# First key products regrouped by halves, value turn placed earlier, four output banks

## The chip, the cores and the metric

The program runs on the eight cores of one Trainium2 chip. Each core computes 74 frames of its own, with no exchange between cores; all eight read the same weights from memory, each into its own on-chip buffers. The metric is the time on the device of the slowest core, in microseconds (us). The kernel before took 666.52 us, the median of three runs (644.66 to 706.05).

## The reference

One layer of a streaming encoder, for 512 prompt frames (seven cores) and 64 new frames of a running stream with 1024 cached frames (the eighth core):

```python
mod = silu(c) @ w_ada + b_ada ; shift, scale, gate = split(mod, 3)
h = rmsnorm(x, norm_g) * (1 + scale) + shift
z = h @ w_in                                   # 2048 x 12296
q, k, v, f_logit, g_a, glu_in, g_b, m_a, m_b = split(z)
q, k = rmsnorm(q), rmsnorm(k)                  # 8 heads of 128
logf = log_sigmoid(f_logit + b_f)
attn = softmax(q k^T * scale + F_q - F_k, causal) @ v     # F = cumsum(logf)
y_a = attn * silu(g_a)
u = lin * sigmoid(gate_)                       # from glu_in
cv = silu(layernorm(depthwise_conv31(u)))
y_b = cv * silu(g_b)
merged = sigmoid(m_a) * (y_a @ w_oa) + sigmoid(m_b) * (y_b @ w_ob)
x = x + gate * (merged @ w_out)
```

It returns x, k, v, logf and the last 30 convolution inputs of both groups. Everything is fp32.

## The kernel before

**Number format.** Every fp32 product is made of three products in the format fp32r: ScalarE (ACT) rounds a weight piece to its upper half `w_hi` (L704), VectorE (DVE) subtracts to get the lower half `w_lo` (L923), and the same is done with the activations (`h_hi`, `h_lo`). TensorE (PE) then adds hi x hi, hi x lo and lo x hi in PSUM. The weights of the modulation (`ada`) and of the output gate (`gate`) are used as they are, without halves.

**The weight stream.** `make_plan` (L90) writes a list STREAM of 338 pieces of 128 x 1024 (512 KB; the pieces `kv0` have 448 KB). SyncE (SP) loads them in that order (L564) into `w_raw`, a ring of 12 slots: piece n is loaded once piece n-12 has been used (L566), and SP stands still until then. In the first stage, steps 0 to 79, there are eight groups of eight `ada` pieces (L1230); each group gives shift and scale of two of the 16 slices of the hidden dimension (rows to columns on PE, L1249; DVE L969 to L973; ACT L751 and L754), and behind it come the two `kv0` pieces of the slices of the group before. A `kv0` piece serves keys and values of heads 0 to 2 and the key of head 3, in seven PSUM banks at once (L1263, 21 products a slice). `KEYS_AT` says at which `ada` pieces of a group they stand in the stream. `forget_logits` (L1242) makes the logits of the forget gate. From `FIRST` (step 80) on the rest of `w_in` follows: chunks of 512 output columns in eight pieces (L1452, 24 products of 128 x 512 for four pieces), mixed with the keys and values of heads 3 to 7 in two pieces each (`kv`, L1433, 24 products a piece) and with the `gate` pieces; then the merge gates (`ma`, `mb`), the two branches (`pa`, `pb`, L1469) and the output (`out`, L1485, L1482).

**The order of everything else.** For the steps from 80 on, `make_plan` places each small stage (a turn, a norm, a score product) at a step of each engine's list, by the PE time that it reckons for each piece (`begins`, `follows`). Each engine runs its list in order: at step n PE multiplies piece n and then does its stages; ACT and DVE do their stages of step n and then prepare the halves of a piece 7 or 8 steps ahead (L902, L1185), so that a stage that waits holds up all halves behind it, and halves that wait for a load hold up the stages behind them.

**Values.** `turn("v", t)` turns the values of head t from feature-major to frame-major (PE, L1306), `v_tok` adds the cached ones (DVE, L1115); only after the turn may ACT copy the values of head t+3 out of bank B_KV into the same place (`keep_kv`, L828). All keys and values from head 3 on go through this one bank, so the next `kv` piece waits for that copy (L1429). `store_v` on SP (L594) writes the values out.

**The end of the first stage.** ACT and DVE wait until the last key product of all seven banks is done (L760, L1007) and then copy six banks out (L763, L1009); chunk `q` 0 reuses bank 0. **The output** has four column blocks j of 16 slices; they use banks 6 and 7 in turn (`B_F + j % 2`), and block 2 waits until DVE has read block 0 (L1478, L1179).

## Time and profile before

| | us |
|---|---|
| median of three runs | 666.52 |
| lowest, highest of them | 644.66, 706.05 |
| the profiled execution | 640.85 |
| its span, slowest core | 639.1 |
| spans of the eight cores | 631.2 to 639.1 |
| PE busy | 597.1 (93% of the span) |
| DVE busy | 468.6 (73%) |
| ACT busy | 364.9 (57%) |
| moved by DMA | 192.53 MB, mean 301 GB/s |

The span is what lies between the first and the last instruction of the slowest core; the profiled execution took 1.75 us more than that. A busy PE is one with a matmul under way, modelled ends included, so it is not PE at its peak. The share of DMA is the mean busy share of the core's 16 DMA engines.

### The profile page before, as it was taken

What the parts mean: (1) busy time and instruction counts of PE and PEld (TensorE: products, weight loads), DVE (VectorE), ACT (ScalarE), POOL (GpSimd) and SP (SyncE); (2) the same over time, 40 slices, a digit from 0 to 9 for tenths busy, and PEclk for the clock granted to TensorE, in tenths of its full rate; (3) what the DMA queues carried; (4) which work ended last, traced back from release to release, by engine and by line L of the source; (5) the groups of instructions that cost most, each with busy time, mean ns of one, the idle gap of its engine ahead of it and who ended that gap; (6) DMA issues with size and microseconds to landing.
All of it is one profiled execution on the core that took longest, in us unless ns stands there. A gap on an engine that the chain in (4) does not pass through costs nothing.

```text
span 639.1 us, 8573 instructions; the slowest of 8 cores (631.2 to 639.1 us)
## 1 busy us (share of the span) xinstructions
PE 597.1 (93%) x3170; PEld 402.6 (63%) x3170; DVE 468.6 (73%) x495; ACT 364.9 (57%) x465; POOL 178.8 (28%) x147
## 2 busy tenths in 40 slices
PE   6469999999999799999999999999999899899987
PEld 4136666666677577776777777776566566555553
DVE  2533333436778938599999979978899599788894
ACT  4432332337557536665572584754976997677762
POOL 3000000000000000079999905999980000000000
PEclk9669999999999799999999999999999999999999
DMA  8999999999999689999997998978999999999993
GB/s 223 312 337 312 337 335 316 340 331 317 302 314 297 229 232 319 287 304 304 292 322 233 315 332 283 320 274 243 300 316 332 342 305 325 316 336 338 319 349 109
DMA packets 58941, 192.53 MB, mean 301 GB/s; under 512 B 10144, under 2 KB 11552, under 8 KB 58313
## 3 DMA queue, kind: packets, MB, share of 16 engines
q1 hardware_dynamic: 58900, 191.99, 93.3%
q8 instruction: 25, 0.41, 0.3%
q14 instruction: 16, 0.13, 0.1%
HBM read 190.62 MB, written 1.34 MB: 300 GB/s over the span
## 4 chain that ended last, share of the span: by engine, by line
PE 70%; DMA 18%; DVE 7%; ACT 2%; issue 1%; SPq 1%; DVEq 0%; ACTq 0%
PE ps L1452 26%; PE ps L1433 16%; DMA w_raw<-in_w 16%; PE ps L1263 9%; DVE w_lo L923 5%; PE ps L1485 3%; PE ps L1469 3%; PE ps L1230 3%; DMA x_t<-in_x 3%; PE ps L1381 2%; PE ps L1362 2%; ACT w_hi L704 1%; SPq L564 1%; PE ps L1369 1%; PE ps L1359 1%
## 5 line engine op out<-in xcount | busy, mean ns | idle before, releaser
L923 DVE TENSOR_TENSOR w_lo<-w_raw,w_hi 128x1024 fp32r<-128x1024 f32 (+1 forms) x240 | 314.5, 1340 | 93.2 <-ACT w_hi L704 92.0
L704 ACT ACTIVATE w_hi<-w_raw 128x1024 fp32r<-128x1024 f32 (+1 forms) x240 | 245.3, 1048 | 160.8 <-DMA w_raw<-in_w 108.6
L687 POOL TENSOR_TENSOR taps<-ext,conv_w 128x296 f32<-128x296 f32 x62 | 80.8, 1304 | 297.6 <-DVE ext L1070 293.1
L1452 PE MATMUL ps<-w_hi,h_hi 128*74 128x512 f32 (+1 forms) x288 | 114.8, 398 | 3.0 <-DVE w_lo L923 2.1
L1452 PE MATMUL ps<-w_lo,h_hi 128*74 128x512 f32 (+1 forms) x288 | 113.1, 393 | 0.0
L1452 PE MATMUL ps<-w_hi,h_lo 128*74 128x512 f32 (+1 forms) x288 | 112.9, 392 | 0.0
L693 POOL TENSOR_TENSOR acc<-taps,acc 128x296 f32<-128x296 f32 x58 | 89.5, 1543 | 0.0
L1433 PE MATMUL ps<-h_hi,w_hi 128*128 128x512 f32 x144 | 58.0, 403 | 4.6 <-ACT kv_raw L828 4.6
L1452 PEld LDWEIGHTS ps<-w_hi,h_hi 128*74 128x74 f32 (+1 forms) x288 | 42.8, 148 | 28.2 <-DVE w_lo L923 5.3
L1452 PEld LDWEIGHTS ps<-w_lo,h_hi 128*74 128x74 f32 (+1 forms) x288 | 42.7, 148 | 23.5
L1433 PE MATMUL ps<-h_lo,w_hi 128*128 128x512 f32 x144 | 57.0, 396 | 0.0
L1433 PE MATMUL ps<-h_hi,w_lo 128*128 128x512 f32 x144 | 56.9, 395 | 0.0
L1452 PEld LDWEIGHTS ps<-w_hi,h_lo 128*74 128x74 f32 (+1 forms) x288 | 42.8, 149 | 20.9
L1263 PE MATMUL ps<-h_hi,w_hi 128*128 128x512 f32 x112 | 47.8, 427 | 1.3 <-DVE w_lo L923 1.3
L935 DVE SCALAR_TENSOR_TENSOR gate_acc<-w_raw,c_silu,gate_acc 128x1024 f32<-128x1024 f32 x32 | 48.0, 1499 | 0.0
L1263 PE MATMUL ps<-h_lo,w_hi 128*128 128x512 f32 x112 | 44.7, 399 | 0.0
L1263 PE MATMUL ps<-h_hi,w_lo 128*128 128x512 f32 x112 | 44.5, 398 | 0.0
L1230 PE MATMUL ps<-w_raw,c_pad 128*32 128x256 f32 x512 | 37.2, 423 | 7.9 <-DMA w_raw<-in_w 6.8
L751 ACT ACTIVATE x_t<-x_t,shift_s,scale_c 128x448 f32<-128x448 f32 x16 | 12.1, 755 | 43.7 <-DVE scale_c L973 43.7
L1433 PEld LDWEIGHTS ps<-h_hi,w_hi 128*128 128x128 f32 x144 | 27.6, 192 | 10.6 <-issue 4.8
L1230 PEld LDWEIGHTS ps<-w_raw,c_pad 128*32 128x32 f32 x512 | 14.9, 118 | 28.4 <-DMA w_raw<-in_w 13.8
L1433 PEld LDWEIGHTS ps<-h_hi,w_lo 128*128 128x128 f32 x144 | 27.6, 192 | 6.0
(189 smaller groups left out, 731.3 us busy)
## 6 DMA issues: line engine op xcount, KB each, us to landing
w_raw<-in_w SPq DMA_DIRECT2D x322, 512.0 KB, 9.1
w_raw<-in_w_kv SPq DMA_DIRECT2D x16, 448.0 KB, 11.0
x_t<-in_x SPq DMA_DIRECT2D x4, 1024.0 KB, 11.8
past_v<-in_past_v SPq DMA_DIRECT2D x8, 320.0 KB, 6.6
past_k<-in_past_k SPq DMA_DIRECT2D x8, 288.0 KB, 8.8
past_v<-in_past_v SPq DMA_DIRECT2D x8, 256.0 KB, 7.6
past_k<-in_past_k SPq DMA_DIRECT2D x8, 224.0 KB, 8.3
x_own<-in_x_own SPq DMA_DIRECT2D x1, 512.0 KB
```

The source lines that it names most:

```text
L687: pool.tensor_tensor(taps[:, w % 2], ext[:, four, w:w + OWN], conv_w[:, four, w:w + 1].broadcast_to([P, HC, OWN]), ALU.mult).then_inc(conv ...
L693: pool.tensor_tensor(acc[:] if w < W else cv[:, four], taps[:, (w - 1) % 2], acc[:] if w > 1 else conv_w[:, four, W:W + 1].broadcast_to([P ...
L704: act.activation(w_hi[:, s % PARTS, 0:w], w_raw[:, n % RING, 0:w], ACT.Copy).then_inc(hi_ready, 1)
L923: dve.tensor_tensor(w_lo[:, n % RING, 0:w], w_raw[:, n % RING, 0:w], w_hi[:, s % PARTS, 0:w].bitcast(F32), ALU.subtract).then_inc(lo_ready, 1)
L935: dve.scalar_tensor_tensor(out=dst, in0=w_raw[:, n % RING], scalar=c_silu[:, k:k + 1], in1=dst, op0=ALU.mult, op1=ALU.add).then_inc(gate_s ...
L1230: mm = pe.matmul(ps[TC * j:TC * (j + 1), B_SS, 0:2 * P], c_pad[:, CK * q + j // 2], w_raw[:, n % RING, 2 * P * j:2 * P * (j + 1)], start=( ...
L1263: mm = pe.matmul(ps[:, j], w[:, P * j:P * (j + 1)], x[:, k], start=(k == 0 and m == 0), stop=(k == KT - 1 and m == 2))
L1362: mm = pe.matmul(ps[0:OWN, b, 0:n], qn[:, t], past_k[:, at - WIN:at - WIN + n] if at else kn[:], start=False, stop=True)
L1433: mm = pe.matmul(ps[:, B_KV], w[:, P * kk:P * (kk + 1)], x[:, k], start=(k == 0 and m == 0), stop=(k == KT - 1 and m == 2))
L1452: mm = pe.matmul(ps[0:WIN - first, chunk_bank(name, c)], x[:, k, first:WIN], w[:, CW * kk:CW * (kk + 1)], start=(k == 0 and m == 0), stop= ...
L1469: mm = pe.matmul(ps[0:OWN, 2 * (j % 2) + b], x[:, k], w[:, CW * kk:CW * (kk + 1)], start=(k == 0 and m == 0), stop=(k == H - 1 and m == 2))
L1485: mm = pe.matmul(ps[0:OWN, B_F + j % 2], x[:, k], w[:, CW * kk:CW * (kk + 1)], start=(k == 0 and m == 0), stop=(k == KT - 1 and m == 2))
```

## The change

Six things change.

1. In group 1 the two key pieces of slices 0 and 1 stand at positions 0 and 5 of the stream instead of 4 and 7 (`FIRST_KEYS_AT`).
2. For slice 0 the products are no longer made bank by bank in threes but in three sweeps: all of hi x hi, then all of w_lo x h_hi, then all of w_hi x h_lo (`keys_part`), and they open after two `ada` pieces of group 1; slice 14 gets the same three sweeps. ACT and DVE make the weight halves for them ahead of the wait for the modulation.
3. The last key products signal each bank by itself (`keys_done`), and the six copies wait for their own bank.
4. `VALUES_AT = 8`: the turn of a head's values no longer waits for the head's scores, and for the three heads whose values are there from the start, not for its copy either. By the plan the turn of head 0 goes from step 106 to 88, of head 7 from 217 to 211, and `keep_kv` of the values of head 3 from step 108 to 102; `store_v` of heads 0 to 2 goes to steps 83, 89 and 95 from 92, 109 and 123, and `past_v_shared` of head 1 from 109 to 91.
5. The eight SiLU calls of the convolution branch are spread over four steps, two each, and `conv_high` comes one step later.
6. The output blocks use four banks (6, 7, 0, 1), and blocks 2 and 3 wait for the last merge instead of for DVE's reading of blocks 0 and 1.

```diff
@@ make_plan
-            if g and q in KEYS_AT:
-                stream.append(("kv0", g - 1, KEYS_AT.index(q)))
+            at = KEYS_AT if g > 1 else FIRST_KEYS_AT      # (4, 7) and (0, 5)
+            if g and q in at:
+                stream.append(("kv0", g - 1, at.index(q)))
...
-        at("sp", max(kept.get((t, 1), first), n), "store_v", t)
+        at("sp", max(kept[t, 1], n) if (t, 1) in kept else first + 3 + 6 * t, "store_v", t)
...
-        n = turn(max(begins(0, b), kept.get((t, 1), first), begins(5, d)), "v", t)
+        n = turn(max(kept.get((t, 1), first + VALUES_AT), begins(5, d)), "v", t)
...
-    at("act", n, "ln_silu")
-    n = begins(4, n)
+    for i in range(H // 2):
+        at("act", n + i, "ln_silu", i)
+    n = begins(1, n + H // 2)
@@ output banks
+        def out_bank(j):
+            return B_F + j if j < 2 else j - 2
@@ ScalarE
             for g in range(GROUPS):
-                if g:
+                if g == 0:
+                    hi(WHERE["kv0", 0, 0])
+                    act.wait_ge(mod_ready, 1)
+                    hidden(0)
+                    hidden_high(0)
+                    hidden(1)
+                    hidden_high(1)
+                    continue
+                if g > 1:
                     hi(WHERE["kv0", g - 1, 0])
-                    hi(WHERE["kv0", g - 1, 1])
+                hi(WHERE["kv0", g - 1, 1])
+                if g == GROUPS - 1:
+                    hi(WHERE["kv0", g, 0])
                 act.wait_ge(mod_ready, g + 1)
...
-            act.wait_ge(w_used, multiplied(KV0_PIECES[-1]))
             act.wait_ge(xn_ready, KT)
             for h in range(HEADS0):
+                act.wait_ge(keys_done, 2 * h + 1)
                 act.activation(kv_raw[:, h, 0], ps[:, 2 * h], ACT.Copy).then_inc(k0_kept, 1)
@@ VectorE
+                elif g == 1:
+                    lo(WHERE["kv0", 0, 0])
+                    x_normed(2)
+                    forget_add(0)
+                    hidden_low(0)
+                    hidden_low(1)
+                    lo(WHERE["kv0", 0, 1])
...
+            lo(WHERE["kv0", GROUPS - 1, 0])
             forget_add(GROUPS - 1)
-            for i in range(2):
-                hidden_low(KT - 2 + i)
-                lo(WHERE["kv0", GROUPS - 1, i])
+            hidden_low(KT - 2)
+            hidden_low(KT - 1)
+            lo(WHERE["kv0", GROUPS - 1, 1])
@@ TensorE, first stage
+            def keys_part(k, high_w, high_x, banks):
+                n = WHERE["kv0", k // 2, k % 2]
+                if high_w and high_x:
+                    pe.wait_ge(hi_ready, SPLIT[n] + 1)
+                    pe.wait_ge(h_hi_ready, k + 1)
+                elif high_x:
+                    pe.wait_ge(lo_ready, SPLIT[n] + 1)
+                else:
+                    pe.wait_ge(h_lo_ready, k + 1)
+                w, x = w_hi[:, SPLIT[n] % PARTS] if high_w else w_lo[:, n % RING], h_hi if high_x else h_lo
+                for j in banks:
+                    mm = pe.matmul(ps[:, j], w[:, P * j:P * (j + 1)], x[:, k], start=(k == 0 and high_w and high_x), stop=False)
+                return mm
...
-                    if g == 1 and q == PIECES // 2 - 1:
+                    if g == 1 and q == 1:
+                        pe.wait_ge(g_ready, 2)
+                        keys_part(0, True, True, range(1, KV0))
                         forget_logits(0)
-                if g:
+                        keys_part(0, False, True, range(1, KV0))
+                        pe.wait_ge(f_added, 1)
+                        keys_part(0, True, True, range(1))
+                        keys_part(0, False, True, range(1))
+                        keys_part(0, True, False, range(KV0 // 2 + 1))
+                if g == 1:
+                    keys_part(0, True, False, range(KV0 // 2 + 1, KV0)).then_inc(w_used, 1)
...
-            for k in range(KT - 2, KT):
-                first_keys(k, range(KV0))
+            keys_part(KT - 2, True, True, range(KV0))
+            keys_part(KT - 2, False, True, range(KV0))
+            keys_part(KT - 2, True, False, range(KV0)).then_inc(w_used, 1)
+            first_keys(KT - 1, range(KV0))
@@ TensorE, output
                     if q == 0 and j >= 2:
-                        pe.wait_ge(y_mult, j - 1)
+                        pe.wait_ge(m_evac, 2 * KT // HC)
...
-                            mm = pe.matmul(ps[0:OWN, B_F + j % 2], x[:, k], w[:, CW * kk:CW * (kk + 1)],
+                            mm = pe.matmul(ps[0:OWN, out_bank(j)], x[:, k], w[:, CW * kk:CW * (kk + 1)],
```

Three places in the engines' lists show what moves. The first is SP's list at the start of the stream, behind the loads of the inputs: `in_w` are the pieces that are not `kv0`, `in_w_kv` the `kv0` pieces. Before:

```order
L564 DMA w_raw<-in_w 128x1024 x10
L564 DMA w_raw<-in_w_kv 128x896
L564 DMA w_raw<-in_w 128x1024 x3
L564 DMA w_raw<-in_w_kv 128x896
L564 DMA w_raw<-in_w 128x1024 x5
```

Now:

```order
L572 DMA w_raw<-in_w 128x1024 x6
L572 DMA w_raw<-in_w_kv 128x896
L572 DMA w_raw<-in_w 128x1024 x5
L572 DMA w_raw<-in_w_kv 128x896
L572 DMA w_raw<-in_w 128x1024 x7
```

Two pieces were loaded ahead of these rows. The first key piece was piece 12 of the stream and is piece 8; the second was piece 16 and is piece 14.

The second place is PE's list from the last `ada` pieces of group 0 (x32) to the end of group 1. The first rows of before, where the products of slice 0 open behind four `ada` pieces of the group, the last row here being the third product:

```order
L1249 MATMUL ps<-pick,mod_rows 128x2 x2
L1230 MATMUL ps<-w_raw,c_pad 32x256 x16
L1242 MATMUL ps<-x_t,wf_pad 32x256 x4
L1230 MATMUL ps<-w_raw,c_pad 32x256 x8
L1263 MATMUL ps<-h_hi,w_hi 128x512
L1263 MATMUL ps<-h_lo,w_hi 128x512
L1263 MATMUL ps<-h_hi,w_lo 128x512
```

Now, the whole of group 1:

```order
L1283 MATMUL ps<-pick,mod_rows 128x2 x2
L1264 MATMUL ps<-w_raw,c_pad 32x256 x8
L1312 MATMUL ps<-h_hi,w_hi 128x512 x6
L1276 MATMUL ps<-x_t,wf_pad 32x256 x4
L1312 MATMUL ps<-h_hi,w_lo 128x512 x6
L1312 MATMUL ps<-h_hi,w_hi 128x512
L1312 MATMUL ps<-h_hi,w_lo 128x512
L1312 MATMUL ps<-h_lo,w_hi 128x512 x4
L1264 MATMUL ps<-w_raw,c_pad 32x256 x24
L1312 MATMUL ps<-h_lo,w_hi 128x512 x3
```

Each `ada` piece is four such products (x8 are two pieces). The 21 products of slice 0 are the same in number; 18 of them now stand behind the second `ada` piece of group 1, the last three still behind its last.

The third place is ACT's list in chunk `gl` 0, steps 102 to 109, around the copy of the values of head 3 out of the one bank for keys and values (`kv_raw<-ps`). Before:

```order
L796 ACTIVATE qn<-ps,q_gs 128x296
L711 ACT_TABLE_LOAD
L843 ACTIVATE sq<-ps,eps_c 128x512
L845 ACTIVATE sq<-sq 128x512
L704 ACTIVATE w_hi<-w_raw 128x1024 x4
L828 ACTIVATE kv_raw<-ps 128x512
L704 ACTIVATE w_hi<-w_raw 128x1024
L853 ACTIVATE probs,stat_sum<-ps,stat_neg 74x1088
```

Now:

```order
L821 ACTIVATE qn<-ps,q_gs 128x296
L853 ACTIVATE kv_raw<-ps 128x512
L719 ACT_TABLE_LOAD
L868 ACTIVATE sq<-ps,eps_c 128x512
L870 ACTIVATE sq<-sq 128x512
L712 ACTIVATE w_hi<-w_raw 128x1024 x5
L878 ACTIVATE probs,stat_sum<-ps,stat_neg 74x1088
```

The copy stood behind four upper halves of weights, each of which waits for its load; now it stands ahead of them and of the table load.

## Rows read from the trace of the kernel before

**Rows 1.** The cores: span, mean granted TensorE clock.
```profile
core 2: 631.2 us, clock 0.977
core 3: 639.1 us, clock 0.974
```

**Rows 2.** Stretches of core 3; last columns: granted clock, DMA share, GB/s.
```profile
112.00:128.00 16.00, 15.62 (x130) 10.18 (x126) 6.87 (x13) 5.20 (x9) 0.00 (x0) 1.00 1.01 340
208.00:224.00 16.00, 11.37 (x41) 8.25 (x40) 14.40 (x16) 8.64 (x12) 0.00 (x0) 0.79 0.67 225
224.00:240.00 16.00, 16.00 (x78) 12.42 (x77) 6.08 (x6) 6.17 (x10) 0.00 (x0) 1.00 0.84 239
272.00:288.00 16.00, 16.00 (x82) 11.96 (x81) 15.82 (x16) 9.29 (x12) 11.75 (x11) 1.00 0.95 305
608.00:624.00 16.00, 13.99 (x61) 8.42 (x60) 14.62 (x15) 11.05 (x11) 0.00 (x0) 1.00 1.01 353
```

**Rows 3.** Chain of waits, core 3: start us, us, what.
```profile
153.68 9.84 PE ps L1263 x42
215.91 7.95 PE ps L1433 x24
229.30 5.44 PE ps L1433 x24
```

**Rows 4.** Waits of PE, core 3: total us, times, longest.
```profile
PE ps L1433 <- ACT kv_raw L828: 4.6, 1, 4.6
PE ps L1263 <- DVE w_lo L923: 1.3, 1, 1.3
PE ps L1452 <- ACT kv_raw L763: 0.8, 1, 0.8
PE ps L1485 <- DVE y_gated L1179: 2.0, 1, 2.0
```

**Rows 5.** Timeline, PE of core 2, step 108: start us, us, what, idle before.
```profile
212.77 0.47 PE L1433 MATMUL ps<-h_hi,w_hi 128*128 128x512 f32 x1 [2.44 <-ACT kv_raw L828]
```

**Rows 6.** Timeline of ACT, core 3, steps 102 to 108.
```profile
204.84 0.49 ACT L796 ACTIVATE qn<-ps,q_gs 128x296 f32<-128x296 f32 x1
214.23 1.06 ACT L704 ACTIVATE w_hi<-w_raw 128x1024 fp32r<-128x1024 f32 x1 [2.32 <-DMA w_raw<-in_w]
215.19 0.58 ACT L828 ACTIVATE kv_raw<-ps 128x512 f32<-128x512 f32 x1
```

**Rows 7.** Two-us stretches of core 3 in group 1.
```profile
44.00:46.00 2.00, 1.85 (x10) 0.95 (x11) 0.00 (x0) 0.00 (x0) 0.00 (x0) 0.50 0.91 277
50.00:52.00 2.00, 2.00 (x21) 0.96 (x20) 0.51 (x2) 0.00 (x0) 0.00 (x0) 1.00 1.02 305
```

**Rows 8.** Timeline of ACT, core 3, the first two key pieces.
```profile
40.68 0.95 ACT L704 ACTIVATE w_hi<-w_raw 128x896 fp32r<-128x896 f32 x1 [0.79 <-DMA w_raw<-in_w_kv]
46.91 0.95 ACT L704 ACTIVATE w_hi<-w_raw 128x896 fp32r<-128x896 f32 x1 [5.28 <-DMA w_raw<-in_w_kv]
```

**Rows 9.** Timeline of SP's issues, core 3.
```profile
40.34 14.22 SPq L564 DMA_DIRECT2D w_raw<-in_w  x3
54.60 0.76 SPq L564 DMA_DIRECT2D w_raw<-in_w_kv  x1
```

**Rows 10.** DMA issues: KB each, median us to landing.
```profile
logf_past<-in_logf_past SPq DMA_DIRECT2D x1, 32.0 KB, 2.9
c_in<-in_c SPq DMA_DIRECT2D x1, 8.0 KB, 1.6
```

**Rows 11.** Loads of w_raw issued from 24 to 60 us, core 3.
```profile
DMA to landing us min/median/max: 7.1/15.9/18.8
```

**Rows 12.** Convolution branch, core 3: Timeline of ACT.
```profile
504.12 2.83 ACT L885 ACTIVATE cv<-cv,ln_gb 128x74 f32<-128x74 f32 x8
```

**Rows 13.** Stretch of four us behind it, core 3.
```profile
512.00:516.00 4.00, 4.00 (x19) 2.46 (x18) 3.51 (x4) 3.97 (x6) 0.00 (x0) 1.00 0.81 285
```

**Rows 14.** Timeline of ACT near the end, core 3.
```profile
619.79 1.06 ACT L704 ACTIVATE w_hi<-w_raw 128x1024 fp32r<-128x1024 f32 x1 [1.37 <-PE ps L1485]
```

44 lines of the change are left out of this document (25 added, 19 removed).

## The prediction, made before the changed kernel was run

> **What bounds the kernel now.** I read the stretches of the span first [rows 2]. The program has three parts. Up to about 150 us the stream of weights is the bound: from 112 to 128 us the share of DMA is 1.01 at 340 GB/s, and the reader is to see that PE is busy without using its time, since the `ada` pieces come no faster. In the middle, 272 to 288 us, PE has 16.00 of 16 us and DMA 0.95 at 305 GB/s: TensorE is the bound, the stream following close behind. At the end, 608 to 624 us, DMA is at 1.01 again, 353 GB/s, and PE waits now and then. So a PE wait removed in the middle should shorten the whole; one removed at either end is worth something only where the stream stood still because of it. One stretch is out of line: from 208 to 224 us PE has 11.37 us at a mean granted clock of 0.79 and DMA a share of 0.67.
>
> The second view is the list of PE's waits [rows 4]. Its largest inner entry is L1433 waiting 4.6 us, once, for ACT's copy L828: the values of head 3 leave the one bank for later keys and values too late for the next key piece. ACT's timeline says why [rows 6]: qn is written at 204.84, but the copy stands behind upper halves, the last of them idle 2.32 us for its load, and starts at 215.19. The chain [rows 3] gives the second half of the price: the 24 products behind the wait take 7.95 us, the same 24 later take 5.44 us, because the clock had fallen.
>
> **The change part by part.**
>
> *Values' turn (4), by far the largest term.* The change puts the turn of head 0 eighteen steps earlier and the copy right behind qn, six steps earlier. At about 205.3 us its bank is complete (piece 101 is multiplied ahead of qn) and its source turned long ago. The 4.63 us of waiting (4.6 in [rows 4]) go, and with them the slow clock, 7.95 - 5.44 = 2.51 us [rows 3]. Sum 7.1 us. The queues passed: PE's four small products move and are not added. On DVE, v_tok moves to step 89, behind q_sums, which waits for the same chunk. On SP, three stores and one load of 256 KB come earlier; each later store waits for the one before to land, with six pieces between them, so I cost it at nothing; if that cover failed, SP would stand still for a few us with ten pieces in flight.
>
> Do these 7.1 us reach the end? The cores are an experiment of their own. Core 2 waits only 2.44 us at that place and starts its products at 212.77 with the fast clock (0.47 us for the first) [rows 5]; core 3 starts at 215.91 and loses another 2.51 us [rows 3]. After that piece they are 3.14 + 2.51 = 5.65 us apart; at the end they are 639.1 - 631.2 = 7.9 us apart [rows 1]. What was lost there was not won back. Hence I carry the gain in full.
>
> *Three sweeps for slice 14 and earlier weight halves (2).* PE waits 1.25 us (1.3 in [rows 4]) for w_lo before the 42 products at 153.68 [rows 3]. The upper halves of slice 14 are complete ahead of the last three products of slice 13, w_lo too, and h_lo is wanted only 14 products later. Gain 1.25 us. What is late next is the lower half of slice 15, one subtraction and 21 products later: covered.
>
> *A signal for each bank (3).* PE's wait of 0.78 us for the first copy L763 (0.8 in [rows 4]) goes: bank 0 is complete eighteen products before the last. Gain 0.78 us. Both lie where the stream no longer sets the time.
>
> *SiLU in pairs (5).* Eight calls hold ACT for 2.83 us [rows 12] and thereby all upper halves; in the four us behind it DMA has only 0.81 [rows 13]. The stream is the bound there, so the price of the block is the stream's lost time, 0.19 x 4 = 0.8 us at most. The work is only spread. I take half, 0.4 us; bounds 0 and 0.8.
>
> *Four output banks (6).* PE waits 2.0 us for DVE's y_gated, once [rows 4]; afterwards ACT waits 1.37 us for a slot [rows 14]. The stream is the bound there, so the whole 2.0 us is the upper bound, 0 the lower; I take 1.0, below ACT's 1.37, because the last load sets most of it.
>
> *First key pieces earlier (1, 2), a loss.* Piece 8 is now the first key piece. Its slot is free only when its last three products are done, behind the last `ada` piece of group 1, and load 20 waits for it, with all loads behind. Before it was piece 12, and load 24 waited: SP issued three loads in the 14.22 us from 40.34 to 54.60 [rows 9], with up to eleven pieces in flight. Landings: pieces 12 and 16 at 40.68 and 46.91 [rows 8], 1.56 us apiece. Piece 17, the group's last, lands at 48.5, piece 19 at 51.6. PE then needs an `ada` piece and three products, 1.3 us at the fast clock and about 2.1 at the slow one (the clock is 0.50 from 44 to 46 us and 1.00 from 50 to 52 [rows 7]; it may fall again, since PE has only single `ada` pieces meanwhile). The slot is free at 49.8 to 50.6, the issue comes 0.5 later. Then the queue must fill: the nearest rows are 1.6 us from issue to landing for 8 KB and 2.9 for 32 KB [rows 10], the far end 7.1, the shortest of a weight piece among others in flight [rows 11]. So the stream stands still for 50.3 + 1.6 - 51.6 = 0.3 us at best, 51.1 + 2.9 - 51.6 = 2.4 by the next row, and 51.1 + 7.1 - 1.56 - 51.6 = 5.0 at worst. I take 1.4, the middle of the first two: nothing else is in flight then, so the short rows are nearest. It counts in full, since the stream is the bound up to 150 us.
>
> The trace shows short transfers of 1.6 and 2.9 us on a core's idle queue [rows 10]. The Trainium skill, DMA: Bandwidth & Descriptors, Anatomy of one DMA, gives a fixed cost of about 2.0 us for each DMA, mostly the receipt of the last bytes. By that rule the hole would be about 51.1 + 2.0 - 51.6 = 1.5 us and the sum would come out 0.1 us higher; it speaks against placing a piece so that only two others are in flight.
>
> *Sum:* 4.63 + 2.51 + 1.25 + 0.78 + 0.4 + 1.0 = 10.6; less 1.4 = 9.2 us. The profiled execution took 640.85, so 631.7. That execution lies 3.8 us under the lowest of the three runs shown, 644.66, and 4% under their median of 666.52. With 9.2 us off the lowest it would be 635.5; between the two I name 634. By the same ratio (0.986) the median of 666.52 would be 657.
>
> **The rivals.**
>
> *The stream bounds the middle too.* The idle share of DMA in the two stretches from 208 to 240 us is (0.33 + 0.16) x 16 = 7.8 us. Removing a pause of 7.1 us takes that reserve, and afterwards the stream is at 0.95 [rows 2], so pieces may land late and PE waits for w_lo. For it: ACT already waited 2.32 us for a load [rows 6]. Against it: the halves are made seven or eight pieces ahead. If half of 7.1 is given back, 640.85 - 9.2 + 3.6 = 635.2, or 639 on the scale of the lowest run.
>
> *The copy stays late.* keep_kv also waits for the first store of values to have landed. If SP, standing at a full ring, issued it late, the pause would remain: 640.85 - 3.4 + 1.4 = 638.8. Against it: the store is planned at step 83, nineteen steps ahead.
>
> *Slower.* The weight stream is the bound from end to end, and the hole at 51 us decides. Then PE's waits in the middle are worth nothing, the hole counts 5.0, and the output banks and SiLU give 1.4 at most: 640.85 + 5.0 - 1.4 = 644.5, or 648 on the other scale. It decides as soon as the hole is larger than what is carried to the end of the gains. For it: shares of 1.01 in the first and last part; against it: 16.00 of 16 us of PE in the middle and the cores' comparison.
>
> *More than summed.* The 5.65 us of the cores became 7.9 at the end. If the gain grows in the same way, 2.3 us more, with no hole and the upper bounds (0.8 and 2.0): 640.85 - 12.0 - 2.3 = 626.6, 2.2% less.
>
> **How the numbers follow.** Forecast 0.56; more than summed 0.18; stream in the middle 0.14; copy late 0.06; slower 0.06. The predicted time is the forecast's, 634. The range goes from 626 (the largest gain) to 658, which takes in all rivals and 657, the forecast on the median shown. About 2% is what a measurement of this kernel can tell from no change, 12.8 us of 640.85. Faster by more than that needs the larger gain: 0.20. Slower by more needs a hole worse than my bound: 0.03. Within 2%: 0.77.
>
> **What would show it.** In the changed profile: no wait of PE for a kv_raw copy at the first product of piece 108, and all products of that piece in about 5.4 us; the stretch 208 to 224 us with PE at 16 and clock 1.00; no gap of PE near 152 and 163 us; between 48 and 56 us one stretch of two us with DMA clearly under 0.9, and everything from group 2 on later by that much; SP's load 20 issued near 51 us. The cores should lie closer together than 7.9 us. The prediction is wrong if the pause merely moves to another `kv` piece, if the hole is above 3 us, or if PE then waits for w_lo between 216 and 450 us.

## The result and the profile after

The changed kernel takes 640.32 us, the median of 20 runs (638.03 to 654.64). The kernel before, run in turn with it on the same chip, takes 643.46, also the median of 20. The ratio is 0.9954, with a 95% interval of 0.9941 to 0.9968: 3.0 us less, where 9.2 were forecast. By the bound of 2% it counts as no change. The profiled execution took 640.95 us.

The ratios here and below leave out executions in which one die ran at a lower clock; the medians and ranges contain them.

The cores of the changed kernel (span, mean granted clock) answer to [rows 1]:

```profile
core 3: 637.2 us, clock 0.975
core 6: 639.2 us, clock 0.975
core 7: 630.6 us, clock 0.983
```

They are 630.6 to 639.2 us, 8.6 apart, no closer than before. The slowest core is now 6, and the rows of this section are core 6's unless another is named.

To see where the time went I read the start of the same instructions in the timelines of all eight cores and took the mean. Each row is a place of the program on PE:

| place | before | after | difference |
|---|---|---|---|
| last `ada` piece of group 7 | 143.08 | 145.39 | +2.3 |
| first product of chunk q | 163.86 | 163.71 | -0.2 |
| scores of head 0 | 206.37 | 209.63 | +3.3 |
| first product of piece 108 | 214.80 | 214.75 | 0.0 |
| scores of head 1 | 239.91 | 237.74 | -2.2 |
| scores of head 7 | 440.13 | 438.54 | -1.6 |
| end of PE | 631.49 | 629.57 | -1.9 |

Three stories stand in this table. The first stage ends 2.3 us later. Between it and chunk q 2.5 us come back. Then the wait that stood at piece 108 is gone, but the scores of head 0, three steps ahead of it, start 3.3 us later, so that piece 108 begins when it began before. What remains is the clock behind it: on the mean core the 24 products of piece 108 took 7.7 us before and take 5.6 now.

**The hole in the stream.** Two-us stretches of core 6; the last three columns are granted clock, DMA share and GB/s:

```profile
48.00:50.00 2.00, 1.27 (x20) 0.29 (x12) 0.00 (x0) 0.00 (x0) 0.00 (x0) 1.00 0.79 295
50.00:52.00 2.00, 1.40 (x13) 0.85 (x13) 0.69 (x2) 0.00 (x0) 0.00 (x0) 1.00 0.34 135
52.00:54.00 2.00, 2.00 (x12) 1.74 (x11) 1.64 (x6) 0.64 (x1) 0.00 (x0) 1.00 0.04 16
54.00:56.00 2.00, 2.00 (x10) 1.68 (x9) 0.00 (x0) 2.00 (x6) 0.00 (x0) 1.00 0.49 176
```

From 52 to 54 us the 16 DMA engines move next to nothing. The idle shares are 0.42, 1.32, 1.92 and 1.02 us, 4.7 in all. SP's timeline, where x7 are seven issues in one row, and the line of its waits from 28 to 64 us say why:

```profile
29.42 23.55 SPq L572 DMA_DIRECT2D w_raw<-in_w  x7
53.01 0.43 SPq L572 DMA_DIRECT2D w_raw<-in_w_kv  x1
SPq L572 <- PE ps L1312: 16.2, 1, 16.2
```

The seven issues of the first row are not evenly spread. SP issued the fifth of them at 35.61 us; the sixth, load 20, goes into the slot of the first key piece, and SP stood 16.2 us for the last three products of slice 0 ahead of it. Its issue, and its row from the list of DMA issues, whose last number is the time in us from issue to landing:

```profile
52.16 0.33 SPq L572 DMA_DIRECT2D w_raw<-in_w  x1
w_raw<-in_w SPq DMA_DIRECT2D x1, 512.0 KB, 5.5
```

The chain of waits across the hole, in order of time:

```profile
32.39 18.17 DMA w_raw<-in_w
50.56 0.04 issue
50.60 0.64 PE ps L1264 x8
51.24 0.91 PE ps L1312 x3
53.49 1.70 SPq L572
55.23 9.41 DMA w_raw<-in_w
```

The group's last piece landed at 50.56 us, where I had 48.5; the piece and the three products then took 0.64 and 0.91 us, 1.55 where I had 1.3 for the fast clock. That piece was late on cores 3 and 6 alone (50.7 and 50.6 us); on the other six it landed at 48.0 to 48.8, as forecast, and load 20 was issued at 49.6 to 50.4. What all eight cores share is the time that load 20 then took to land: 3.4 to 5.9 us, where I had 1.6 or 2.9. Averaged over the cores the DMA share from 48 to 56 us is 0.67 where it was 1.00, which is 2.6 us of idle DMA, and the first stage ends 2.3 us later.

**Between 145 and 208 us.** The gaps of PE near 152 and 163 us are gone: from the last `ada` piece to chunk q every core takes 18.3 us where it took 20.8.

**The new wait.** PE's timeline and its list of waits show it (last in brackets: the idle time before the row):

```profile
204.09 0.42 PE L1370 MATMUL ps<-ident,nat 74*128 74x74 f32 x4
212.13 0.69 PE L1418 MATMUL ps<-g_rows,sel 128*74 128x512 f32 x3 [2.95 <-issue]
PE ps L1418 <- issue: 3.0, 1, 3.0
```

L1418 are the scores of head 0. They wait for `turn_read`, that is for ACT's reading of the turned queries, `qn`. The turn itself was done on PE at 204.09 us. "issue" only means that the profile names no releaser; ACT's timeline does (a table load and one small call between the second and the third row are left out):

```profile
203.04 1.06 ACT L712 ACTIVATE w_hi<-w_raw 128x1024 fp32r<-128x1024 f32 x1 [4.02 <-DMA w_raw<-in_w]
204.79 1.06 ACT L712 ACTIVATE w_hi<-w_raw 128x1024 fp32r<-128x1024 f32 x1 [0.68 <-DMA w_raw<-in_w]
208.65 1.06 ACT L712 ACTIVATE w_hi<-w_raw 128x1024 fp32r<-128x1024 f32 x1 [0.90 <-DMA w_raw<-in_w]
210.28 1.06 ACT L712 ACTIVATE w_hi<-w_raw 128x1024 fp32r<-128x1024 f32 x1 [0.57 <-DMA w_raw<-in_w]
211.24 0.49 ACT L821 ACTIVATE qn<-ps,q_gs 128x296 f32<-128x296 f32 x1
211.63 0.59 ACT L853 ACTIVATE kv_raw<-ps 128x512 f32<-128x512 f32 x1
```

`qn` stands behind upper halves, and each of these waits for its load: 4.02, 0.68, 0.90, 0.57 us. It is written at 211.24, on core 3 of before at 204.84 [rows 6]. The copy `kv_raw` follows at once, as the change meant it to, and nobody waits for it now. The same wait stands on all eight cores, 1.2 to 3.7 us. It is the old pause in another place: something that stands in ACT's order behind a load that comes late.

**The loads come late because the stream is at its limit here.** Stretches of core 6, to be read beside [rows 2]:

```profile
176.00:192.00 16.00, 16.00 (x79) 11.32 (x78) 11.77 (x14) 9.66 (x12) 0.00 (x0) 1.00 0.99 301
192.00:208.00 16.00, 16.00 (x78) 11.64 (x77) 12.59 (x14) 8.95 (x12) 0.00 (x0) 1.00 0.99 283
208.00:224.00 16.00, 13.05 (x58) 9.18 (x57) 12.26 (x14) 12.60 (x16) 0.00 (x0) 1.00 0.98 347
```

The third row has PE at 13.05 us and DMA at 0.98, where the row of before had 11.37 and 0.67. Before, the stream had a reserve only behind the pause. In the two rows ahead of it DMA is at 0.99, PE is at 16.00 of 16, and yet only 301 and 283 GB/s are moved; by 208 us the mean core has received 64.49 MB where it had 65.29. Nearly all of that difference is the hole's: from 48 to 56 us it received 1.75 MB where it had 2.51. The experiments show that this debt alone does not make the wait. The waits of SP in this stretch show two that were not there:

```profile
SPq L601 <- DVE v_tok L1149: 2.8, 1, 2.8
SPq L620 <- DVE kn L1136: 2.5, 1, 2.5
```

L601 is the load of `past_v` that was moved forward. SP stands 2.8 us for DVE's `v_tok` with the weight pieces behind it in its queue. Whether that matters is for the experiments; the wait for `kn` is there in kernels that lose nothing, too (g1 has 2.6 us of it).

### The profile page after: what moved, and what is told of

Read it like the earlier page. It is cut to its first block, busy times and chain, and to the rows that moved or that the text cites. A ratio compares the mean times of both kernels' runs of the same rounds, so it can differ in the third digit from the quotient of the medians.

```text
span 639.2 us, 8573 instructions; the slowest of 8 cores (630.6 to 639.2 us)
## 1 busy us (share of the span) xinstructions
PE 599.9 (94%) x3170; PEld 400.6 (63%) x3170; DVE 468.9 (73%) x495; ACT 366.2 (57%) x465; POOL 178.5 (28%) x147
## 4 chain that ended last, share of the span: by engine, by line
PE 68%; DMA 18%; DVE 5%; SPq 4%; ACT 2%; issue 2%; ACTq 0%; DVEq 0%
PE ps L1511 24%; DMA w_raw<-in_w 18%; PE ps L1492 14%; PE ps L1294 8%; PE ps L1528 5%; DVE w_lo L949 4%; PE ps L1544 4%; PE ps L1264 3%; PE ps L1421 2%; PE ps L1440 2%; SPq L628 2%; ACT w_hi L712 1%; SPq L572 1%; PE ps L1312 1%; PE ps L1418 1%
## 5 line engine op out<-in xcount | busy, mean ns | idle before, releaser
L701 POOL TENSOR_TENSOR acc<-taps,acc 128x296 f32<-128x296 f32 x58 | 88.1, 1519 | 0.0
L1492 PE MATMUL ps<-h_hi,w_hi 128*128 128x512 f32 x144 | 57.0, 396 | 0.0
L1492 PE MATMUL ps<-h_hi,w_lo 128*128 128x512 f32 x144 | 56.2, 390 | 0.0
L1492 PE MATMUL ps<-h_lo,w_hi 128*128 128x512 f32 x144 | 56.1, 389 | 0.0
L1294 PE MATMUL ps<-h_hi,w_hi 128*128 128x512 f32 x98 | 42.0, 429 | 0.0
L1294 PE MATMUL ps<-h_lo,w_hi 128*128 128x512 f32 x98 | 39.3, 401 | 0.0
L1294 PE MATMUL ps<-h_hi,w_lo 128*128 128x512 f32 x98 | 39.1, 399 | 0.0
```

The source lines that it names most:

```text
L701: pool.tensor_tensor(acc[:] if w < W else cv[:, four], taps[:, (w - 1) % 2], acc[:] if w > 1 else conv_w[:, four, W:W + 1].broadcast_to([P ...
L1294: mm = pe.matmul(ps[:, j], w[:, P * j:P * (j + 1)], x[:, k], start=False, stop=(k == KT - 1 and m == 2))
L1492: mm = pe.matmul(ps[:, B_KV], w[:, P * kk:P * (kk + 1)], x[:, k], start=(k == 0 and m == 0), stop=(k == KT - 1 and m == 2))
```

## The experiments

e1 to f4 ran on a chip where the kernel before takes 650.7 us; g, h and i ran where it takes 642.7, 641.7 and 642.2. Every ratio is against the kernel before on the same chip, and the names are: "ends" = the three sweeps of slice 14 and the signal for each bank; "values" = the values' turn (`VALUES_AT`) with the three stores and the load of `past_v` that move with it on SP.

The theories, as the expectations use them. **A:** the hole at 51 us makes the stream late, and this makes `qn` late. **B:** the stream is the bound from 80 pieces on in any case, so that what PE gains is given back as a wait for it. **C:** the stores and the load that were moved forward on SP hold the stream back. **D:** a PE that starts earlier stands idle longer, and the clock falls.

### Each part alone: e1, e2, e3

**e1**: the kernel before with the first key pieces at places 0 and 5 and slice 0 in sweeps, and nothing else of the change.

```diff
-            if g and q in KEYS_AT:
+            at = KEYS_AT if g > 1 else FIRST_KEYS_AT
+            if g and q in at:
...
+                        keys_part(0, True, True, range(1, KV0))
...
+                    keys_part(0, True, False, range(KV0 // 2 + 1, KV0)).then_inc(w_used, 1)
```

> The kernel before with only the first group changed: key pieces at positions 0 and 5 of group 1, slice 0 in three sweeps, halves ahead of the modulation. Theory A (the held slot opens a hole in the weight stream, and being a hole in a stream-bound stage it is paid to the end): share of DMA under 0.6 in some two-us stretches between 48 and 56 us, last ada piece 2 us later on the mean of the cores, whole kernel 1.5 to 4 us slower than before (ratio 1.002 to 1.006). Rival (the hole is filled again from the slack of the stream in the middle): the same hole, but ratio 0.999 to 1.001.

Measured: 652.11 us, ratio 1.0022 (0.9998 to 1.0045). The hole is there on this chip too, core 6, from 50 to 52 us:

```profile
50.00:52.00 2.00, 2.00 (x11) 1.72 (x12) 1.68 (x7) 0.00 (x0) 0.00 (x0) 1.00 0.36 135
```

The last `ada` piece starts at 147.98 us on the mean core; in e4 below, the same chip without the hole, at 145.85. This part brings nothing by itself and costs 1.4 us. That lies in theory A's range, but the interval takes in the rival's too.

**e2**: before with the values' turn and its SP moves alone.

```diff
-        n = turn(max(begins(0, b), kept.get((t, 1), first), begins(5, d)), "v", t)
+        n = turn(max(kept.get((t, 1), first + VALUES_AT), begins(5, d)), "v", t)
...
-        at("sp", max(kept.get((t, 1), first), n), "store_v", t)
+        at("sp", max(kept[t, 1], n) if (t, 1) in kept else first + 3 + 6 * t, "store_v", t)
```

> The kernel before with only the values' turn, its stores and its load placed earlier. Theory A (the new wait at the scores of head 0 comes from the hole in the stream): PE waits under 1 us at the scores of head 0, the wait at piece 108 is gone, 5 to 7 us gained (ratio 0.989 to 0.992). Theory B (the stream is itself the bound in steps 80 to 108, so the wait only moves from piece 108 to the next thing that stands on ACT behind late halves): 2 to 4 us of waiting at the scores of head 0, only the slow clock is won back, gain 1.5 to 3 us (ratio 0.995 to 0.998).

Measured: 645.22 us, ratio 0.9908 (0.9882 to 0.9934), 6.0 us less, twice what the whole change gives. The scores of head 0 already wait on all eight cores, 0.2 to 1.9 us. There is no hole in this kernel, so theory A cannot be the cause of that wait. The wait is shorter than theory B had it, and the gain is as large as theory A had it.

**e3**: before with the ends alone.

```diff
-            act.wait_ge(w_used, multiplied(KV0_PIECES[-1]))
             for h in range(HEADS0):
+                act.wait_ge(keys_done, 2 * h + 1)
...
-            for k in range(KT - 2, KT):
-                first_keys(k, range(KV0))
+            keys_part(KT - 2, True, True, range(KV0))
+            keys_part(KT - 2, False, True, range(KV0))
+            keys_part(KT - 2, True, False, range(KV0)).then_inc(w_used, 1)
+            first_keys(KT - 1, range(KV0))
```

> The kernel before with only the sweeps for slice 14 and the signal for each bank. PE starts chunk q 2.0 us earlier in any case. Theory A: these 2.0 us reach the end (ratio 0.996 to 0.998). Theory B: the stream bounds steps 80 to 108, so the wait at piece 108 grows by most of the 2.0 us and nothing is gained (ratio 0.999 to 1.001).

Measured: 650.3 us, ratio 0.9979 (0.9958 to 1.0000), 1.4 us less. From the last `ada` piece to chunk q every core takes 18.3 us, in e1 on the same chip 20.9, so the 2.5 us are won there. By piece 108 most of that is lost again: in e1 PE waits 4.3 us there on the mean core; in e3, on cores 0 to 3, it waits 4.8 us there and 1.6 us at the scores of head 0. That is what theory B said, with the scores as a second place of waiting. The ratio lies between the two theories and does not tell nothing from 2.7 us.

### The change without the hole: e4

```diff
-                        keys_part(0, True, False, range(KV0 // 2 + 1))
-                if g == 1:
-                    keys_part(0, True, False, range(KV0 // 2 + 1, KV0)).then_inc(w_used, 1)
+                        keys_part(0, True, False, range(KV0)).then_inc(w_used, 1)
```

The last three products of slice 0 move in front of the `ada` pieces, so that the slot is free at once.

> The changed kernel, but with the last three products of slice 0 in the block behind the second ada piece, so that the slot of the first key piece is free about 4 us earlier. The hole must be gone: share of DMA over 0.9 in the stretches from 48 to 56 us, last ada piece back at 143 us on the mean of the cores. Theory A: the wait at the scores of head 0 falls under 1 us and the kernel is 7 to 9 us faster than before (ratio 0.986 to 0.989). Theory B: the wait at the scores stays at 2 us or more; gain over before 4 to 5 us (ratio 0.992 to 0.994), about 2 us more than the changed kernel.

Measured: 648.49 us, ratio 0.9948 (0.9920 to 0.9976), the same as the change, and less gain than either theory had. The hole is gone, core 6:

```profile
48.00:56.00 8.00, 7.20 (x69) 4.89 (x62) 2.43 (x8) 2.87 (x6) 0.00 (x0) 1.00 1.01 316
```

But the wait of the scores is still there. Core 6 again, two stretches, two lines of SP's waits and one of PE's:

```profile
192.00:208.00 16.00, 15.38 (x70) 10.99 (x68) 12.44 (x14) 8.84 (x11) 0.00 (x0) 1.00 1.00 271
208.00:224.00 16.00, 11.65 (x41) 7.62 (x42) 11.95 (x13) 11.83 (x15) 0.00 (x0) 0.79 0.96 294
SPq L613 <- DVE v_tok L1171: 2.8, 1, 2.8
SPq L620 <- DMA out_v<-kv_raw: 1.5, 1, 1.5
PE ps L1452 <- ACT qn L838: 5.0, 1, 5.0
```

PE has 11.65 us at a clock of 0.79, nearly what the kernel before had there. On this core the profile names the releaser of the 5.0 us; by core the wait is 3.4 to 5.0. Theory A falls: the stream is not behind any more at 56 us, and `qn` is written as late as in the change, at 211.55 us. Two suspects stand in the rows: 271 GB/s at a share of 1.00, and SP standing still for `v_tok` and for the store before, with the weight pieces behind it.

### The moves on SP: f1, f2, f3, f4, g2, g3

**f1**: before with ends and values. **f2**: the same with the stores and the load back at their old places.

```diff
-        at("sp", max(kept[t, 1], n) if (t, 1) in kept else first + 3 + 6 * t, "store_v", t)
+        at("sp", max(first, n), "store_v", t)                       # t < 3
...
-        at("sp", n + 3, "past_v_shared", t + 1)
+        at("sp", max(begins(0, b), first) + 3, "past_v_shared", t + 1)   # t = 0
```

> The kernel before with the sweeps for slice 14, the signal for each bank and the values' turn with its stores and its load: both gains together, no hole, nothing else. Theory D (steps 80 to 108 are bound by the stream; the 2 us that PE starts earlier only lengthen its idle time at the scores of head 0 until the clock falls): chunk q starts 2.0 us earlier than with the values alone, yet piece 108 starts 1 to 2.5 us later, ratio 0.993 to 0.996, which is worse than the values alone (0.9908). Additive rival: ratio 0.987 to 0.990.

> As the last one, but the stores of the values and the load of the cached values stay at their old places on SP. Theory C (it is SP's part of the change, small stores and SP standing still for one to land, that slows the weight stream): qn comes 1 to 2 us earlier, the clock holds, ratio 0.987 to 0.991. Theory D (PE's early start and the fallen clock): within 0.0015 of the run with the stores early.

Measured: f1 648.11 us, ratio 0.9961 (0.9937 to 0.9985); f2 643.33 us, ratio 0.9883 (0.9860 to 0.9907). The two intervals are apart: the moves on SP cost 5.1 us here. Core 0 from 208 to 224 us, f1 and then f2:

```profile
208.00:224.00 16.00, 12.13 (x47) 8.40 (x48) 12.43 (x14) 12.21 (x15) 0.00 (x0) 0.79 0.98 316
```
```profile
208.00:224.00 16.00, 15.09 (x67) 11.06 (x68) 13.29 (x16) 12.51 (x17) 0.00 (x0) 1.00 1.00 312
```

The wait of the scores is 2.6 to 5.8 us by core in f1; in f2 it is 1.8 or less on seven cores and 3.7 on one. The price of the wait is again more than its length: from the scores of head 0 to piece 108 the cores take 6.1 us in f1, with the fallen clock, and 4.2 in f2.

**f3** is f2 without the ends.

> The kernel before with the values' turn alone; stores and load stay late on SP. Theory C: 1 to 2 us better than with them moved (ratio 0.988 to 0.989). Theory D: the same as with them moved (0.9908, within 0.0015).

Measured: 645.08 us, ratio 0.9916 (0.9885 to 0.9946), the same as e2's 0.9908. So without the ends the place of the stores and the load makes no difference in time that these intervals show, although the wait at the scores, 1.1 to 1.6 us on cores 4 to 7 of e2, is gone on the same cores of f3. With the ends, where PE arrives 2.5 us earlier, it makes 5.1 us.

**f4** is f1 with `qn` one step earlier on ACT.

```diff
-            at("act", n + 1, "q_cols", c)
+            at("act", n, "q_cols", c)                               # c = 0
```

> Both gains together, and ACT writes qn one step earlier, ahead of one more upper half that waits for its load. Theory D: PE's wait at the scores of head 0 is shorter by one load, about 1.6 us, the clock holds on most cores, piece 108 starts as early as with the values alone or earlier; ratio 0.989 to 0.992. If the halves of the next pieces are what PE waits for: the wait only moves on by a piece and the ratio stays at 0.993 to 0.996.

Measured: 643.91 us, ratio 0.9918 (0.9886 to 0.9949). The scores of head 0 start at 209.23 us, in f1 at 211.27. The loads were left as they are in f1: one upper half fewer stands ahead of `qn`, and 2.8 of the 5.1 us are back, though the two intervals just overlap. PE's wait at the scores falls from 4.7 to 2.2 us on the mean core, which shows the step between the stream and PE: it is ACT's order.

**g2** is f1 with the load alone at its old place, **g3** is f1 with the stores alone at theirs.

> f1 (ends and values' turn) with the load of past_v alone back at its old place; the four value stores stay early. Theory C1 (SP standing still for a store's source or for the store before it, with pieces behind it, is what costs): ratio stays at f1's 0.996 (648), SP still shows a wait of 2 to 3 us each at L620-like store lines and v_tok. Theory C2 (the extra load among the pieces costs): the ratio falls to f2's 0.988 (643), piece 108 at 212.

> f1 with the value stores back at their old places and the load of past_v left early. Theory C1 (the stores cost): ratio 0.988 (643), SP without a wait for v_tok or for the store before, piece 108 at 212. Theory C2 (the load costs): stays at 0.996 (648). Both partly: about 0.992 in this and in g2.

Measured: g2 636.97 us, ratio 0.9921 (0.9897 to 0.9945); g3 635.50 us, ratio 0.9899 (0.9873 to 0.9925). The wait of the scores is 0.7 to 4.0 us in g2, and 2.3 or less in g3, none on three cores. With both late and on a chip like theirs the ratio is 0.9891 (i3, below): the load alone costs nothing that can be measured, though SP stands 3.0 us for `v_tok` in g3 too; the stores alone cost 1.9 us, with intervals that just overlap. The expectations put the cost of 5.1 us in one of the two or half in each; it came mostly with the stores, and smaller. Both moves together were not run on this chip, so that it stays open whether together they cost more than their sum.

### Packets or waits: i1, i2, i3

Over 48 us f1 and f2 handle as many packets as each other, but f1 moves less. From 164 to 212 us, core 0 of f1 and then of f2:

```profile
DMA packets 4499, 13.86 MB, mean 289 GB/s; under 512 B 1012, under 2 KB 1147, under 8 KB 4496
```
```profile
DMA packets 4492, 14.78 MB, mean 308 GB/s; under 512 B 819, under 2 KB 958, under 8 KB 4487
```

That looked as if a packet of 296 B, one row of a store, took the time of one of 4 KB. Three kernels try it: **i1** is f2 with three extra loads of 37 KB as 128 rows of 296 B, at the steps of the three early stores; **i2** has the same bytes as 16 rows of 2368 B; **i3** has none.

```diff
+    PLAN["sp"].setdefault(FIRST + 3 + 6 * i, []).append(("extra", i))     # i = 0, 1, 2
...
+                    rows, n = SHAPE                                         # i1: (128, 74); i2: (16, 592)
...
+                    dst = cv[at:at + 16] if rows == 16 else cv[:, t:t + 1]
+                    sp.dma_start(dst, a["w"][8 + t][at:at + rows, 0:n].rearrange("p (c o) -> p c o", o=OWN)).then_inc(extra_in, 16)
```

> f2 (ends and values' turn, stores and load at their old places) with three extra loads of 37 KB on SP, at the steps where the change puts its three stores; each brings 128 rows of 296 B into room that is free until the convolution writes it, waits for nothing, and is read by nobody. If small packets cost like large ones (C-packets): each takes the stream about the time of a weight piece, 1.5 us, 3 to 4.5 us in all ahead of the scores of head 0, which then wait 2 to 4 us on most cores; ratio 0.993 to 0.996. If SP's waits are to blame (C-waits): nothing changes, ratio as i3, 0.988.

> The same as i1 with the same 37 KB each, brought as 16 rows of 2368 B instead of 128 of 296 B. C-packets: 16 packets are an eighth of a weight piece, 0.2 us each; ratio within 0.002 of i3. If it is the number of DMAs or their bytes that costs rather than their packets: as i1.

> f2 once more, on the chip of i1 and i2, as their baseline: ratio 0.9883 as before, no wait or under 2 us of the scores of head 0 on nearly all cores.

Measured: i1 636.57 us, ratio 0.9891 (0.9860 to 0.9921); i2 635.39 us, 0.9884 (0.9858 to 0.9910); i3 635.84 us, 0.9891 (0.9863 to 0.9919). The three are the same. Core 6 of i1 in the same stretch:

```profile
DMA packets 4939, 15.01 MB, mean 313 GB/s; under 512 B 1257, under 2 KB 1385, under 8 KB 4935
```

419 small packets more than i3 has (838), and only 0.31 MB less (15.32); on the mean core 0.07 MB less. The equal counts of f1 and f2 misled me: small packets of loads are not the price. Small loads that wait for nothing can be put among the pieces at no cost that the ratio shows. What is left of theory C is what i1 lacks: that SP waits, with the pieces behind it, for the store before to land, or that a store occupies the engines otherwise than a load does. On the mean core g2, with the stores early, moves 14.61 MB in these 48 us, and g3, with the load early, 15.20, where i3 has 15.17. No run was made to tell the two apart, but h1 below, the change once more, has no wait of SP for a store before on any core and still moves 14.69 MB where h2, with the moves taken back, has 15.33. So that wait is not needed for the loss; what a store does to the stream otherwise stays open.

### The change mended: g1, h1, h2, h3

**g1** is e4 with f2's edit: the whole change without the hole, with stores and load at their old places.

> The change with the last three products of slice 0 moved ahead (so that slot of the ring is free early, as in e4) and with the value stores and the load of past_v back at their old places on SP (as in f2). Theory C (the moved stores and load hold the stream and with it qn back, and cost what the values' turn gives): the wait of the scores of head 0 falls from the 2 to 5 us of e4 and f1 to under 1 us on most cores, piece 108 begins at about 212 instead of 217.6, and the run is at 641 to 643 beside a before of 650.7, ratio 0.985 to 0.988. Theory A' (what holds the first key products' early start back is its own, not the SP moves): the ratio stays at e4's 0.9948, about 647. In between, 0.990 to 0.992, would mean that the earlier start of PE (theory D: lower clock behind a longer idle) costs about 2 us of its own.

Measured: 635.42 us, ratio 0.9880 (0.9855 to 0.9906), 7.7 us less than before. Core 6 again, the same two stretches as for e4:

```profile
192.00:208.00 16.00, 16.00 (x74) 11.23 (x73) 12.25 (x14) 10.74 (x13) 0.00 (x0) 1.00 0.99 288
208.00:224.00 16.00, 16.00 (x72) 12.72 (x71) 15.49 (x17) 9.91 (x12) 0.00 (x0) 1.00 1.00 308
```

PE has 16.00 of 16 us at clock 1.00 in the second row, and so it has on all eight cores. No core waits at the scores. ACT's row and the chain of the same core:

```profile
203.86 0.49 ACT L840 ACTIVATE qn<-ps,q_gs 128x296 f32<-128x296 f32 x1
```
```profile
208.78 5.46 PE ps L1528 x24
```

`qn` at 203.86, with the same work ahead of it as in e4 (211.55); piece 108 follows at 208.8 and its 24 products take 5.46 us. On the mean core piece 108 begins at 208.62 us where it began at 214.80 before, the scores of head 1 at 231.60 (239.91), and PE ends at 624.48 (631.49). This is the gain that the prediction described; it reaches the end nearly whole. With it theory B falls as a bound: the same stream feeds a PE that is 6 us ahead. And a PE that starts earlier loses nothing by that (theory D) once nothing makes it wait.

The hole and the moves on SP were both mended in g1, so three more runs separate them.

**h1**: the change itself once more.

> The change itself, once more, on the same chip as the next two: ratio 0.9954 as measured, the scores of head 0 standing 1 to 4 us for the queries' columns, the hole of 2 us mean at the start of the last piece of the first stage (143.0 to 145.0).

Measured: 638.52 us, ratio 0.9954 (0.9934 to 0.9974), as at first.

**h2**: the change with f2's edit; the hole stays.

> The change with nothing but its value stores and the load of past_v back at their old places on SP; the hole in the stream stays. If the SP moves alone are to blame and the hole is absorbed (theory C): ratio 0.988 as in g1, about 5 us under h1. If the hole (2.0 us mean) is a debt of its own that comes back once the SP moves are gone: 0.991, about 3 us under h1, and the first product of chunk q 2 us later than g1's 161.7. If the hole were the main cause (theory A, refuted by e4 so far): no better than h1, 0.9954.

Measured: 634.72 us, ratio 0.9905 (0.9872 to 0.9938). Against h1 on the same chip that is 0.0049 of 641.7, or 3.1 us for the moves on SP; the two intervals just overlap. On two cores 0.2 and 0.6 us of the scores' wait are left, on the others none. What the hole still costs is not settled: the last `ada` piece starts at 145.01 us where g1, on another chip, has 143.43, the scores of head 0 come at 206.38 where g1 has 204.68, but PE ends at 624.28 and 624.48, and the ratios' intervals overlap. It costs the first stage about 2 us (1.6 here, 2.1 in e1 against e4, 2.3 in the change), and the end between nothing and those 2 us.

**h3**: g1 with f4's edit.

> g1 (no hole, stores and load late) with the queries' columns one step earlier on ACT. In g1 the scores of head 0 no longer wait on any core, so this should give nothing: ratio 0.988. If ACT's order still costs in runs that the profile does not show: 0.985.

Measured: 632.04 us, ratio 0.9858 (0.9831 to 0.9884), 9.1 us less. It is the best version found. That it beats g1 isn't shown, since their intervals overlap and they weren't timed side by side.

### The late edits alone: g4

```diff
-                        pe.wait_ge(y_mult, j - 1)
+                        pe.wait_ge(m_evac, 2 * KT // HC)
...
-        at("act", n, "ln_silu")
+        for i in range(H // 2):
+            at("act", n + i, "ln_silu", i)
```

> The kernel before with nothing but the two late edits: the SiLUs of the convolution's branch spread over the steps, and four banks for the output's halves. The prediction's terms: 0.4 for the SiLUs and 1.0 for the banks, in all 1.4 us: ratio 0.9978, about 649.3, and no wait of the output's products for y_gated. Rival (the stream bounds these stages as well, so that a wait gone on PE comes back as a wait for a load): 650.7, ratio 1.000.

Measured: 642.84 us, ratio 0.9997 (0.9977 to 1.0017). PE's waits from 560 to 640 us on core 4, the slowest of this kernel:

```profile
PEld ps L1583 <- DVE w_lo L971: 7.7, 12, 1.3
PE ps L1583 <- DVE w_lo L971: 2.9, 5, 0.9
```

The same lines of core 4 of before:

```profile
PEld ps L1485 <- DVE w_lo L923: 6.4, 8, 2.8
PE ps L1485 <- DVE y_gated L1179: 2.4, 1, 2.4
PE ps L1485 <- DVE w_lo L923: 1.0, 2, 0.8
```

The wait of 2.4 us for `y_gated` is gone, and five short waits for lower halves of weights have taken its place, 2.9 us where two made 1.0. The weight loads (PEld) wait for the same halves 7.7 us where it was 6.4.

## Why the prediction was wrong in its size

Direction and class were right, and 640 lies in the range; the gain forecast was three times the one measured. By the prediction's own steps:

- **"Stores and load on SP, I cost it at nothing": the step that failed.** The price is 3.1 us in the change (h2 against h1) and 5.1 us with ends and values alone (f2 against f1). The prediction named what would happen if the cover failed, that SP would stand still for a few us with ten pieces in flight, and then took nothing. I had looked at the transfers' bytes and at SP's own time. The bytes of small loads did cost nothing (i1). SP stood 2.8 us for `v_tok` ahead of the load, which alone is harmless (g3). It also stood for the store before to land, 0.2 to 2.8 us on four cores of e4 and about 1 us on two of the changed kernel, but on no core of h1, which loses as much. With the stores early the stream moved less at an unchanged busy share; how they do that is the part left open.
- **"Their source turned long ago": what is late next.** I asked only whether the copy would find its bank. The copy did come early after `qn`; but `qn` itself stood behind upper halves that wait for loads, and it became the last to arrive, for the scores. The prediction read that ACT idled 2.32 us for a load in just this stretch [rows 6] and used it for a rival alone.
- **4.63 and 2.51 us for the wait and the slow clock: mechanism right, size a little off.** They are core 3's numbers. On the mean core of before the wait was 3.9 us and the slow clock cost 2.1. Alone they brought 6.0 us (e2) and 5.5 (f3) of 7.1. In g1 both are gone on every core, the wait and the clock, and piece 108 begins 6.2 us earlier.
- **1.25 and 0.78 us for the ends: right in place, 0.4 us too small.** 20.8 us became 18.3, 2.5 us, on every core. That they reach the end by themselves was not right: alone most of them was lost again by piece 108 (e3, 1.4 us at the end, interval 0 to 2.7).
- **The hole, 1.4 us: too small, for the time that a drained queue needs.** The first stage starts its last piece 2.3 us later on the mean; 2.6 us of DMA are idle on the mean core and 4.7 on core 6, near the upper bound of 5.0. The issue came when the prediction had it, on six of eight cores at 49.6 to 50.4 us. The term that was wrong is the one from issue to landing: 1.6 and 2.9 us, from the rows of 8 and 32 KB [rows 10], where load 20 took 3.4 to 5.9. That is between those rows and the 7.1 us that were set aside as the far end [rows 11]. The Trainium skill, DMA: Bandwidth & Descriptors, Anatomy of one DMA, was used with its fixed part of 2.0 us alone. That section adds the bytes divided by 436 GB/s, which for a piece of 512 KB makes 3.2 us in all, an estimate, and it describes the path through GpSimd, while these loads are issued by SP. The measured 3.4 to 5.9 us begin just above that estimate. Whether the hole counts in full at the end, as the prediction had it, is not settled (h2).
- **SiLU 0.4 and banks 1.0 us: nothing.** 0.2 us measured, interval from 1.1 worse to 1.5 better (g4). The prediction said that the stream bounds this part and took half of the upper bound all the same.
- **Clock of the three products**: costed for either level; the fast one held on core 6 (0.91 us).

Added up: 9.2, less 1.2 for the late edits, 0.9 for the hole (2.3 in place of 1.4), 1.1 for values and clock (6.0 in place of 7.1), and 3.1 for SP, and 0.4 more for the ends, is 3.3 us, and 3.0 were measured. The terms come from different kernels and chips, and each is uncertain by more than the difference, so that their agreement is largely luck.

Of the rivals, "the stream bounds the middle too" came nearest. It had half of the 7.1 us given back to waits for `w_lo`; it was given back to a wait for `qn` instead, behind the same loads. The cores' comparison that spoke against it was misread. The prediction gave core 2 the fast clock for all of piece 108 because its first product took 0.47 us. Two rows of core 2 of before, its third product and the first of the next piece:

```profile
213.32 0.63 PE L1433 MATMUL ps<-h_hi,w_lo 128*128 128x512 f32 x1
219.92 0.39 PE L1452 MATMUL ps<-w_hi,h_hi 128*104 128x512 f32 x1
```

From the third product on the clock had fallen there too. Core 2 ends the piece 7.15 us after its start, and the two cores are then 3.8 us apart, not 5.65; the scores of head 1 begin 3.8 us apart as well. What core 3 had lost was indeed not won back, but the growth from 3.8 to 7.9 us has other causes, which were not looked for, and "more than summed" loses its ground. Nor does the comparison say that a core can be earlier than the stream lets it. "The copy stays late" and "slower" did not happen. Of what was to be seen in the profile, the wait at piece 108 went, its products took 5.6 us, the gaps near 152 and 163 us went, the hole came, and load 20 was issued near 51 us. The stretch from 208 to 224 us at 16 us of PE and clock 1.00 came on no core of the change; it came on all eight in g1, once the moves on SP were taken back.

## What to carry to other kernels

A wait removed on the bounding engine is worth what the next latest arrival allows: for the place behind it and for every place of that engine ahead of it up to the last synchronisation, ask when each operand's last producer runs and what stands in front of it in its queue. Upper halves that wait for loads stand on ACT in front of small, urgent work; whatever PE gains is lost as soon as these loads are not early. And a transfer moved forward on the queue that feeds the bound resource is to be priced, or left where it was: here three stores of 37 KB and a load of 256 KB, put some steps forward to be out of the way, took back 3 to 5 of the 6 to 8 us that the rest had brought (h1 against h2, f1 against f2).

## What the runs showed of the hardware

- **The DMA share does not say how much is moved.** With stores and load forward, the mean core of e4 moves 295, 291, 294 and 248 GB/s in the four stretches of 8 us from 176 to 208 us, at shares of 0.98 to 1.00; f2 on the same chip, with them at their old places, 335, 316, 244 and 311 at 0.96 to 1.01. The share counts the time that packets take, and the packets of the pieces took longer: from 164 to 212 us one of 4 KB took 217 ns in f1 and 206 in f2, 207 in h1 and 201 in h2. But it took 207 in the kernel before too, so this is no measure of the stores alone. Small packets of loads alone do not bring this about (i1).
- **A store of 37 KB lands slowly behind weight pieces.** The median from issue to landing of `out_v` on core 6 of e4 from 160 to 212 us, beside a piece of 512 KB in the same stretch:

```profile
w_raw<-in_w SPq DMA_DIRECT2D x28, 512.0 KB, 12.0
out_v<-kv_raw SPq DMA_DIRECT2D x3, 37.0 KB, 11.2
```

  Issued into a full queue this small transfer took about as long as a large one. A store that waits for the store before therefore needed a distance of more than 11 us here; six pieces were not enough on four cores of e4.
- **A load into a nearly empty queue lands sooner, but not at once.** Load 20 of the change, 512 KB, issued with no more than two others in flight, took 3.4 to 5.9 us by core; in the kernel before, load 20, issued behind more of them, took 15.0 to 17.0.
- **A wait of PE costs once more in clock.** From the scores of head 0 to piece 108, the same instructions: 3.9 us in g1, where PE didn't wait and the granted clock was 1.00 throughout, and 5.9 in e4, where it had waited 3.4 to 5.0 us and the mean clock from 208 to 224 us was 0.79 to 0.89 (the lower of the two levels, 1.2 GHz, for part of it).
